# Value products of an attention with the probabilities as the stationary operand

**Profiler page.** The page is one execution under the profiler, slowest core; times in us unless marked ns, Lnnn a source line. Parts: engine busy times, 40 slices in busy tenths (PEclk is TensorE's granted clock), DMA queues, the critical chain, the costliest instruction groups (busy, mean ns, idle before and its releaser), DMA issues.

```text
span 2223.7 us, 36203 instructions; the slowest of 8 cores (2217.4 to 2223.7 us)
## 1 busy us (share of the span) xinstructions
PE 2060.4 (93%) x10784; PEld 983.3 (44%) x10784; DVE 1112.2 (50%) x2103; ACT 1030.0 (46%) x2197; POOL 146.7 (7%) x247
## 2 busy tenths in 40 slices
PE   4778989999999999999999998999999999999898
PEld 1333444444444444444444444444454444444443
DVE  3366455553555625456356535556355544445434
ACT  2445354444645465554443454444555436544312
POOL 2000001100000000000000000000000000000000
PEclk8899999999999999999999999999999999999999
DMA  9968659984588632336234632336233352333343
GB/s 208 198 127 215 171 98 184 190 223 164 110 192 183 222 111 86 124 124 218 95 142 140 227 121 102 124 123 219 95 123 132 136 190 91 129 114 143 114 152 114
DMA packets 90179, 331.91 MB, mean 149 GB/s; under 512 B 7480, under 2 KB 47816, under 8 KB 61328
## 3 DMA queue, kind: packets, MB, share of 16 engines
q0 software_dynamic: 70480, 243.62, 41.2%
q1 hardware_dynamic: 19520, 85.98, 11.0%
HBM read 322.32 MB, written 50.33 MB: 168 GB/s over the span
## 4 chain that ended last, share of the span: by engine, by line
PE 76%; DMA 7%; DVE 6%; ACT 6%; issue 5%; ACTq 0%; DVEq 0%; SPq 0%; POOLq 0%
PE pbank L882 19%; PE pbank L874 17%; PE pbank L717 8%; PE pbank L845 5%; PE pbank L755 4%; PE pbank L765 4%; PE pbank L866 4%; PE pbank L853 4%; PE pbank L721 3%; DMA sb_wsl<-w_out 2%; PE pbank L711 2%; DMA sb_wsl<-w_in 1%; DMA wcopy<-sb_VA 1%; DVE sb_hAC L1081 1%; DMA sb_wsl<-w_xkv 1%
## 5 line engine op out<-in xcount | busy, mean ns | idle before, releaser
L953 ACT ACTIVATE sb_PT<-pbank 128x512 bf16<-128x512 f32 (+3 forms) x640 | 327.9, 534 | 422.0 <-DVE pbank L1135 340.3
L874 PE MATMUL pbank<-sb_hAC,sb_wsl 128*128 128x512 bf16 (+2 forms) x2112 | 450.0, 359 | 6.8 <-DVE sb_hAC L1081 6.1
L874 PEld LDWEIGHTS pbank<-sb_hAC,sb_wsl 128*128 128x128 bf16 x2112 | 196.6, 97 | 218.6 <-issue 14.8
L882 PE MATMUL pbank<-sb_wsl,sb_big 128*128 128x512 bf16 x1152 | 273.4, 384 | 10.2 <-DVE sb_big L1234 6.3
L1222 DVE SCALAR_TENSOR_TENSOR sb_x<-pbank,sb_stat,sb_x 128x512 f32<-128x512 f32 x256 | 191.3, 749 | 167.8 <-PE pbank L882 166.9
L1234 DVE TENSOR_TENSOR sb_big<-sb_rtmp 128x512 bf16<-128x512 bf16 x256 | 108.7, 425 | 296.5 <-ACT sb_rtmp L1026 296.0
L765 PE MATMUL pbank<-sb_PT,sb_VA 128*128 128x512 bf16 (+3 forms) x640 | 224.5, 352 | 10.8 <-ACT sb_PT L953 10.5
L1026 ACT ACTIVATE sb_rtmp<-pbank 128x512 bf16<-128x512 f32 x256 | 152.1, 597 | 170.5 <-PE pbank L874 165.9
L755 PE MATMUL pbank<-sb_QTx,sb_KTx 73*128 73x512 bf16 (+3 forms) x640 | 224.0, 352 | 3.4 <-ACT sb_rlx L1019 1.5
L882 PE MATMUL pbank<-sb_kmT,sb_big 128*128 128x512 bf16 x896 | 209.3, 380 | 0.0
L717 PE MATMUL pbank<-sb_hAC,sb_wsl 128*128 128x512 bf16 x800 | 182.2, 384 | 3.5 <-DMA sb_wsl<-w_in 1.7
(11 more groups left out here) (160 smaller groups left out, 2272.0 us busy)
## 6 DMA issues: line engine op xcount, KB each, us to landing
sb_wsl<-wcopy POOLq DMA_DIRECT2D x146, 1024.0 KB, 6.2
sb_kmT<-wcopy POOLq DMA_DIRECT2D x45, 1024.0 KB, 6.2
wcopy<-sb_wsl SPq DMA_DIRECT2D x19, 1024.0 KB, 9.4
out<-sb_x SPq DMA_DIRECT2D x32, 512.0 KB, 7.0
sb_x<-x SPq DMA_DIRECT2D x28, 512.0 KB, 9.6
sb_xt<-x SPq DMA_DIRECT2D x27, 512.0 KB, 5.8
sb_wsl<-w_up POOLq DMA_DIRECT2D x12, 1024.0 KB, 14.6
sb_kmT<-w_down POOLq DMA_DIRECT2D x8, 1024.0 KB, 13.2
```

The costliest lines, as they stand in the source:

```text
L874: i = e.matmul(bank[:, c0:c1], wk[:, k, cb * 128:(cb + 1) * 128], hAC[:, HC, k, c0:c1], start=k == 0, stop=k == 7)
L882: i = e.matmul(bank[:, :], big[:, k, tsl], wk[:, k, :], start=k == 0, stop=k == 7)
L953: e.activation(PT[:, j.n % 4, j.c:512], bank[:, j.c:512], AF.Exp).then_inc(S["ex.act"], 1)
```

**Timings so far.**

| | before |
|---|---|
| time, median of 3 (us) | 2225.64 |
| time of the profiled execution (us) | 2225.18 |
| its span, slowest core (us) | 2223.7 |
| TensorE busy | 2060.4 us, 93% |
| weight loads busy | 983.3 us, 44% |
| VectorE busy | 1112.2 us, 50% |
| ScalarE busy | 1030.0 us, 46% |
| mean granted TensorE clock, that core | 0.977 |

**Task.**

```python
h = rms_norm(x, norm_mix[l])
proj = h @ w_in[l]
qa, ka, va, qg, kg, vg, glr, rg = jnp.split(proj, offsets, axis=-1)
o_a = moba_attention(qa.reshape(B, T, 8, 64), ka.reshape(B, T, 8, 64), va.reshape(B, T, 8, 64), rp_table)
...
x = x + jnp.concatenate([o_a, o_g], axis=-1) @ w_out[l]
# then cross-attention into 256 memory tokens, a squared-ReLU MLP, and a final RMSNorm

def moba_attention(q, k, v, rp_table):   # own block (causal) and the best 3 of the past blocks of 256 keys
    ...
    p = jax.nn.softmax(s, axis=-1).astype(v.dtype)
    return jnp.einsum('hqcl,hqcld->hqd', p_sel, v_sel) + jnp.einsum('hql,hld->hqd', p_own, v_own)
```

**Modification.** The probabilities become the stationary operand, in blocks of 128 keys x 128 queries, and the values of a head with one column of ones (65 columns) are streamed. The four blocks of queries take 65 columns each of one bank. The result has tokens on the partitions; VectorE takes the reciprocal of the sums (four for each partition) and multiplies them into Otok. For each pair of heads four transposes on TensorE and one copy on ScalarE bring the outputs into mixT. The jobs of these transposes ("ht") are put in some jobs behind the pair's last product, and those that are left at the end of a group behind the first projection job of the next one.

```diff
+    def heads_across():
+
+        for b in P.late:
+            P.add("ht", bank=P.pool(), frees=("ht.act",), **b)
+        P.late = []
...
             P.add("qp", bank=P.pool(), frees=("qp.act", "qp.dve"), w=w, c=cb, xn=hn, **a)
             slot(0, 1)
+            if cb == 0:
+                heads_across()
...
                 P.release(6 + h % 2, ("ho.dve", P.n_of("ho")))
+                if h % 2:
+                    pairs.append((len(P.jobs), h))
+
+        def pair_across():
+            if pairs and pairs[0][0] + 5 < len(P.jobs):
+                P.add("ht", bank=P.pool(), frees=("ht.act",), h=pairs.pop(0)[1], **a)
...
             j.b = 6 + h % 2
+            pair_across()
             head_out()
...
         head_out()
+        P.late = [dict(h=h, **a) for _, h in pairs]
...
             last_fin(i - 2)
+            heads_across()
...
-        rl = sb("rl", [128, G], F32)
+        Otok = sb("Otok", [128, 2, TT, 128], BF16)
+        hrec = sb("hrec", [128, 2, TT], F32)
...
-                    v0 = (j.h % 2) * 64
-                    e.matmul(bank[:, j.c:512], VA[:, j.t, j.h // 2, v0:v0 + 128], PT[:, j.n % 4, j.c:512],
-                             start=j.t == 0, stop=j.t == 4 * j.g + 3).then_inc(S["pv.pe"], 1)
+                    v0 = (j.h % 2) * 127
+                    for q in range(j.c // 128, TT):
+                        i = e.matmul(bank[:, q * 65:(q + 1) * 65], PT[:, j.n % 4, q * 128:(q + 1) * 128],
+                                     VA[:, j.t, j.h // 2, v0:v0 + 65], start=j.t == 0 and q == 0, stop=j.t == 4 * j.g + q,
+                                     skip_group_check=True)
+                    i.then_inc(S["pv.pe"], 1)
+                elif j.kind == "ht":
+                    e.wait_ge(S["ho.dve"], gi * 8 + j.h + 1)
+                    for q in range(TT):
+                        i = e.transpose(pbh[j.b][:, q * 128:(q + 1) * 128], Otok[:, j.h // 2 % 2, q, :], ident_b[:])
+                    i.then_inc(S["ht.pe"], 1)
...
-                                e.wait_ge(S["ho.dve"], gi * 8 + 2 * k + 2)
+                                e.wait_ge(S["ht.act"], gi * 4 + k + 1)
...
-                elif j.kind == "ho":
-                    lo, oo = (64, 0) if j.h % 2 == 0 else (0, 64)
-                    e.wait_ge(S["pv.pe"], j.at)
-                    if j.n:
-                        e.wait_ge(S["ho.dve"], j.n)
-                    e.activation(rl[lo:lo + 64, :], bank[lo:lo + 64, :], AF.Ln).then_inc(S["hln.act"], 1)
-                    e.wait_ge(S["hln.act"], j.n + 1)
-                    e.activation(rl[oo:oo + 64, :], rl[lo:lo + 64, :], AF.Exp, scale=-1.0).then_inc(S["ho.act"], 1)
+                elif j.kind == "ht":
+                    e.wait_ge(S["ht.pe"], j.n + 1)
+                    e.copy(mixT[:, j.h // 2, :], pbh[j.b][:, 0:512]).then_inc(S["ht.act"], 1)
...
-                    oo = 0 if j.h % 2 == 0 else 64
-                    e.wait_ge(S["ho.act"], j.n + 1)
-                    e.tensor_tensor(mixT[oo:oo + 64, j.h // 2, :], bank[oo:oo + 64, :], rl[oo:oo + 64, :],
+                    o0 = j.h % 2
+                    o4 = bank[:, 0:TT * 65].rearrange("p (q d) -> p q d", d=65)
+                    e.wait_ge(S["pv.pe"], j.at)
+                    e.reciprocal(hrec[:, j.h % 2, :].unsqueeze(2), o4[:, :, 64 - 64 * o0:65 - 64 * o0]).then_inc(S["hr.dve"], 1)
+                    e.wait_ge(S["hr.dve"], j.n + 1)
+                    if j.n >= 4 and o0 == 0:
+                        e.wait_ge(S["ht.pe"], j.n // 2 - 1)
+                    e.tensor_tensor(Otok[:, j.h // 2 % 2, :, o0 * 64:(o0 + 1) * 64], o4[:, :, o0:o0 + 64],
+                                    hrec[:, j.h % 2, :].unsqueeze(2).to_broadcast([128, TT, 64]),
                                     ALU.mult).then_inc(S["ho.dve"], 1)
```

More of the change, by code:

```diff
@@ L73, in __init__ @@
         self.mlp_norm = [0] * TT
+        self.late = []
     def n_of(self, kind):
@@ L256, in attention @@
         heads = []
+        pairs = []
         def score(idx):
@@ L607, in build @@
         for name in (
-                "norm2.pe qp.pe kp.pe vp.pe gp.pe vg.pe lr.pe rp.pe gate.pe mt.pe qk.pe pv.pe ga.pe gb.pe gk.pe gc.pe gd.pe "
+                "norm2.pe qp.pe kp.pe vp.pe gp.pe vg.pe lr.pe rp.pe gate.pe mt.pe qk.pe pv.pe ht.pe ga.pe gb.pe gk.pe gc.pe gd.pe "
                 "ge.pe gf.pe kx.pe vx.pe op.pe wk.pe vw.pe xs.pe xl.pe xo.pe up.pe dn.pe "
                 "ssq.act lnv.act rstd.act qp.act kp.act vp.act gp.act vg.act lr.act ga.act sp.act rp.act mt.act "
-                "ex.act hln.act ho.act gb.act gk.act gd.act gln.act gr.act gs.act kx.act vx.act wk.act vw.act xs.act xln.act xl.act "
+                "ex.act ht.act gb.act gk.act gd.act gln.act gr.act gs.act kx.act vx.act wk.act vw.act xs.act xln.act xl.act "
                 "up.act fsq.act fln.act fr.act "
                 "const.dve t5c.dve start.dve xn.dve norm2.dve qp.dve kp.dve ks.dve gp.dve vg.dve gm.dve top.dve "
-                "gate.dve t5.dve ho.dve gq.dve gc.dve gr.dve gn.dve ge.dve gf.dve kx.dve vx.dve wk.dve vw.dve op.dve xp.dve xo.dve ones.dve up.dve "
+                "gate.dve t5.dve hr.dve ho.dve gq.dve gc.dve gr.dve gn.dve ge.dve gf.dve kx.dve vx.dve wk.dve vw.dve op.dve xp.dve xo.dve ones.dve up.dve "
                 "dn.dve fin.dve "
```

**Outcome.** The edit saved 1.5% of the run time.

The changed kernel takes 2193.3 us (median), the kernel before 2226.77 us in the same comparison. The ratio is 0.9851, 95% interval 0.9829 to 0.9873: 33 us, or 1.5%, faster. The averages over the eight cores come from one profiled execution of each kernel; that of the changed kernel was its fastest, so the mean spans lie further apart (43 us) than the ratio says.

A forecast was written before the change was run, and what follows sets the result against it. The prediction took TensorE, busy for 93% of the span, to bound the kernel. It summed 38 us from TensorE, transposes taken off, and 4 us from earlier evictions, together 42, to a forecast of 2184 us, range 2162 to 2220.

The forecast's parts named there:

- 38 us from TensorE: Value products and new transposes on TensorE: the part of its saved work counted as lying on the chain, 38 us.
- 7 us of new transposes: Turning outputs back on TensorE: 128 added transposes, starting about every 56 ns, add 7 us.
- 4 us from the other engines: ScalarE and VectorE, about half busy: without Ln, Exp and the 97 us wait, evictions come a little earlier, 4 us.
- A block of 65 columns: Value products: each of 2,176 blocks takes near 30 ns, its load hidden behind the stream, 65 us in all.
- the way in which it could have ended slower: Value products: 128-row loads do not hide, blocks take 60 ns or more; about 2246 us, 0.9% slower; no separate chance.
- TensorE's 45 us: Value products: about 117 us replaced by 65 us of blocks and 7 us of transposes, about 45 us less work.

**Why the prediction was right about the time and wrong about its parts.**

The time of 2193.3 us lies in the forecast range of 2162 to 2220, 9 us above the 2184 us that were forecast. The sum behind the forecast was 38 us from TensorE, with 7 us of new transposes taken off, and 4 us from the other engines, together 42; measured were 33. Both terms were mis-sized, in opposite directions, and one cost was left out.

**Two gains and one loss make the 33 us, and the larger gain is the relief of ScalarE and VectorE; TensorE's shorter stream is the smaller.** With the Ln and the Exp of the row sums taken out of the kernel before, and VectorE's wait for them with it, the time fell by 38 us (ratio 0.9828, interval 29 to 48 us), about as much as the whole change brings. It was measured there and not in the changed kernel. Streaming 65 columns in place of 128 is worth 21 to 28 us, and the way back to features on the partitions takes 33 away again. The intervals of the two gains touch (29 to 48 us, and 14 to 28 for the stream); by the mean spans of eight cores they are 43 and 28 to 30 us. The prediction gave the relief 4 us: both engines were about half busy, and it counted only evictions that come a little earlier. That was the step that failed. Share of busy time is not what counts: both engines serve their queues in order, and a head's end put 1.2 us of ScalarE's work and up to 3.2 us of VectorE's standing (waiting for another engine) in front of bias adds, exponentials and cross-attention sums, for which TensorE did stand. With only VectorE's wait taken out the gain was 14 us; with ScalarE's Ln and Exp cut to one short Ln, which also shortened VectorE's stand from 97.6 to 39.3 us, it was 23 us. Without Ln and Exp TensorE's waits fell by 32 us in the mean of eight cores, and the time in which it had 1.2 GHz in place of 2.4 by 20 us, worth 10 more. One place of the kernel before shows both: the granted clock fell to half just behind a stand of TensorE of 2.42 us and stayed there through one of 4.03 us (a mean of 0.57 over 12 us), and without Ln and Exp the second stand is 1.03 us and the clock is back after some 7 us in place of 10. The page "TensorE: Matmul & The Clock Gate" of the Trainium skill says, in its section "Architectural detail: the array is 16× 32×32, not 1× 128×128", that ScalarE's and VectorE's queues are strictly first in, first out. The trace agrees: VectorE stood 2.13 us for one Exp with a bias add behind it whose scores were already there.

**TensorE's work was forecast well, its worth was not.** A block of 65 columns was put at 30 ns with its load hidden; the trace shows four in 0.13 us, 32 ns each, where 128 columns take 56. So the way in which it could have ended slower, loads of 128 rows that don't hide, did not come about. The section "Back-to-back issue gap" of the page "TensorE: Matmul & The Clock Gate" of the Trainium skill gives, for a matmul by itself at the higher clock, columns / 2.4 + 2.5 ns, as an estimate 29.6 ns at 65 columns and 55.8 at 128; the trace agrees to within 3 ns. For a sustained stream with loads that section has 81 ns at 128 columns; here they start every 56 ns, and the measurement decides. But when the changed kernel streamed 128 columns again, which is 49 us more work for TensorE, it lost only 21 us (28 by the mean spans). The prediction put 38 of TensorE's 45 us on the chain; of the 49 us of the stream it was about half. The rest turned into waits, 16.5 us more than with 128 columns, most of all for the exponentials that feed the value products, and into lower clock (4 us).

**The way back to features on the partitions cost 33 us, where 7 us of TensorE's time were counted.** Without the transposes and their copies the changed kernel takes 2156.12 us (ratio 0.9701). Of the 33 us, 7 are the transposes by their rate and 15.5 a stand of TensorE in front of them, nearly all of it at the ends of seven groups. There VectorE's queue is in order too: in one of them the last value product started at 1720.49 us and VectorE took the reciprocal of its sums at 1726.81, behind three residual sums and three final norms, while TensorE had 16 matmuls of the MLP and one projection job to do and then stood for 1.80 us. Some 10 us are not accounted for, and the difference is known to some 14 us. With the transposes moved three jobs back, and no other edit, the kernel took 2175.31 us (ratio 0.9765), 19 us better. The prediction counted the transposes' rate and not what they wait for.

Put together: 38 us of relief, about 28 us from the narrow stream (the changed kernel without transposes, 0.9701, against the kernel before without Ln and Exp, 0.9828), less 33 us for the way back, is 33. These are steps from one kernel to the next, so their sum has to come out; each step is uncertain by some 9 to 16 us, and with the transposes in place the narrow stream is worth the 21 us above. It is also why TensorE's waits are as long after the change as before, 155.7 and 153.2 us: along the same steps they fell to 120.7 us with the relief, grew to 139.0 with the shorter stream, and to 155.7 with the transposes. That the prediction came out close was luck, as two errors nearly cancel: 34 us too little for the relief (4 for 38), and 43 us too much for TensorE with its transposes (38 for 28 less 33).

**What to carry to other kernels.**

An engine that is half busy can still cost time when its queue is in order: before a small reduction or reciprocal is called free, read what stands behind it in the queue, on that engine and on the one that waits for it, and follow it to the engine that is nearly full. A matmul with few streamed columns and a weight load each is as cheap as its columns say, down to 65 here, so among layouts the one that leaves the fewest columns to stream is worth a trial; but what its result needs to be turned back belongs into the sum, with its wait. Such turning back should come several jobs after the result that it needs, where something else can run.

**What the runs showed of the hardware.**

The same 10,784 matmuls were busy for 2060.4 us in the kernel before and for 2048.1 us without Ln and Exp, by the pages of one core each; on the six cores of either with complete records it is 2060.6 and 2046.3 us in the mean. TensorE's busy time thus holds part of what its waits cost here: with fewer and shorter stands the time at half clock fell from 99 to 79 us in the mean of eight cores. But the sum of the waits doesn't give that time: the kernel before and the changed one stand for 153.2 and 155.7 us, with 99 and 80 us at half clock, and moving the transposes back took 13 us of stands away and left the 80 us as they were.
